# Subtracting a layer norm's mean on VectorE, and taking hi products first, in a two-path decoder trunk

## What was changed

The eight subtractions of a layer norm move from GpSimd to VectorE: three ahead of its wait for RS, the others one behind each scaled tile. ScalarE squares the mean first and copies it second. A fresh unit takes, for each tile, the products with the H part (by WH and WL) for both column halves, waiting for XH alone, and then those with the L part.

```diff
-            def layer_norm(n):                                    # GpSimd
-                pool.wait_ge(mean_copied, 2 * n + 1)
-                for d in range(KT):
-                    pool.tensor_tensor(X[:, d, :], X[:, d, :], MEAN[:, :], ALU.subtract).then_inc(off_ready, 1)
-
-            layer_norm(0)
...
                     for k in range(nk):                           # TensorE, fresh unit
-                        pe.wait_ge(fresh[0], fresh[1] + k + 1)
-                        for c in range(2):
-                            for w, a, n in ((WH, xh, 0), (WH, xl, 1), (WL, xh, 2)):
-                                for h in range(2):
-                                    mm = pe.matmul(PS[:, base + 2 * c + h, 0:HALF], w[:, r, k, c * P:c * P + P],
-                                                   a[:, k0 + k, h * HALF:(h + 1) * HALF],
-                                                   start=(first and k == 0 and n == 0),
-                                                   stop=(last and k == nk - 1 and n == 2))
-                            if k == nk - 1:
-                                mm.then_inc(half_done, 1)
+                        for part, pairs in enumerate((((WH, xh), (WL, xh)), ((WH, xl),))):
+                            pe.wait_ge(fresh[part], fresh[2] + k + 1)
+                            for c in range(2):
+                                for n, (w, a) in enumerate(pairs):
+                                    for h in range(2):
+                                        mm = pe.matmul(PS[:, base + 2 * c + h, 0:HALF], w[:, r, k, c * P:c * P + P],
+                                                       a[:, k0 + k, h * HALF:(h + 1) * HALF],
+                                                       start=(first and k == 0 and part == 0 and n == 0),
+                                                       stop=(last and k == nk - 1 and part == 1))
+                                if part and k == nk - 1:
+                                    mm.then_inc(half_done, 1)
...
-                pair(0, (xl_ready, KT * ln))
+                pair(0, (xh_ready, xl_ready, KT * ln))
...
             def layer_norm(n, next_units=None):                   # ScalarE
                 squares(n, 7)
                 act.wait_ge(mean_ready, n + 1)
-                act.activation(halves(MEAN[:, :]), PS[:, 4:6, 0:HALF], ACT.Copy, scale=1.0 / D).then_inc(mean_copied, 1)
                 act.wait_ge(sqa_ready, 6 * n + 6)
                 act.activation(halves(MSQ), PS[:, 4:6, 0:HALF], ACT.Square, scale=1.0 / D).then_inc(mean_copied, 1)
+                act.activation(halves(MEAN[:, :]), PS[:, 4:6, 0:HALF], ACT.Copy, scale=1.0 / D).then_inc(mean_copied, 1)
...
             def layer_norm(n, next_units=None):                   # VectorE
-                dve.wait_ge(mean_copied, 2 * n + 2)
+                def off(d):
+                    dve.tensor_tensor(X[:, d, :], X[:, d, :], MEAN[:, :], ALU.subtract).then_inc(off_ready, 1)
+
+                dve.wait_ge(mean_copied, 2 * n + 1)
                 dve.wait_ge(sqm_done, n + 1)
                 dve.scalar_tensor_tensor(halves(RS[:, :]), PS[:, 6:8, 0:HALF], 1.0 / D, halves(MSQ), ALU.mult, ALU.subtract
                                          ).then_inc(rs_ready, 1)
+                dve.wait_ge(mean_copied, 2 * n + 2)
+                for d in range(3):
+                    off(d)
                 dve.wait_ge(rs_ready, 3 * n + 3)
                 for d in range(KT + 1):
                     if d < KT:
                         dve.wait_ge(off_ready, KT * n + d + 1)
                         dve.scalar_tensor_tensor(X[:, d, :], X[:, d, :], LNG[:, n, d:d + 1], RS[:, :],
                                                  ALU.mult, ALU.mult).then_inc(scaled, 1)
+                    if d + 3 < KT:
+                        off(d + 3)
                     if d >= 1 and n < 5:
                         dve.wait_ge(xh_ready, KT * (n + 1) + d)
...
```

More of the change, by code:

```diff
@@ L531, in _ @@
             store_state(RH - 1, 7)
-            for n in (1, 2, 3):
-                layer_norm(n)
             pool.wait_ge(half_done, 2 * UB["q"])
@@ L577, in _ @@
                                  ).then_inc(wp_ready, 1)
-            for n in (4, 5):
-                layer_norm(n)
             for d in range(0, KT, 2):
@@ L636, in plain @@
                     unit(UB[stage] + j, j % 2, UK, 0, XH, XL, True, True, (ready, base + j) if base + j else None,
-                         (xl_ready, KT * 4) if stage == "q" and j == 0 else None)
+                         (xh_ready, xl_ready, KT * 4) if stage == "q" and j == 0 else None)
             def bias_line():
@@ L666, in outs @@
                              (res_done, i * 2 + (4 * ln + j // 3)),
-                             (hl_ready, FT * n + k0) if fresh and j < 3 else None,
+                             (hh_ready, hl_ready, FT * n + k0) if fresh and j < 3 else None,
                              mid=ln if fresh and j == 3 else None)
@@ L726, in head_unit @@
                     unit(h * 6 + (UB["ret_in"] + j), j % 2, UK, 0, XH, XL, True, True,
-                         None if fresh else (free[0], h * 2 + free[1]), (xl_ready, KT) if fresh else None)
+                         None if fresh else (free[0], h * 2 + free[1]), (xh_ready, xl_ready, KT) if fresh else None)
                 for j in range(4):
@@ L806, in _ @@
                          (res_done, i + 4) if i else (g_ready, 2 * RH),
-                         (og_lo, UK * r) if i == 0 else None, mid=1 if i == 1 and r == 0 else None)
+                         (og_hi, og_lo, UK * r) if i == 0 else None, mid=1 if i == 1 and r == 0 else None)
             layer_norm(1)
@@ L937, in _ @@
             for j in range(4):
-                unit(UB["o"] + j, j % 2, UK, 0, HH, HL, True, True, (res_done, 4 * 4 + j), (og_lo, 4 * RH) if j == 0 else None,
+                unit(UB["o"] + j, j % 2, UK, 0, HH, HL, True, True, (res_done, 4 * 4 + j), (og_hi, og_lo, 4 * RH) if j == 0 else None,
                      mid=4 if j == 1 else None)
```

## What the kernel has to compute

```
def layer_norm(x, g, b):
    mu = mean(x); var = mean((x - mu)**2)
    return (x - mu) * rsqrt(var + eps) * g + b
def post_norm(x, fx, g, b):
    return layer_norm(alpha * x + fx, g, b)
for l in range(2):
    x = post_norm(x, 0.5 * swiglu(x, ffn_w_in[l, 0], ffn_w_out[l, 0]), ...)
    h = retention_mixer(x, ...) if l == 0 else diff_mixer(x, ...)
    x = post_norm(x, h, ...)
    x = post_norm(x, 0.5 * swiglu(x, ffn_w_in[l, 1], ffn_w_out[l, 1]), ...)
```

## Baseline

| | |
|---|---|
| time, median of 3 runs (lowest to highest) | 2626.66 us (2621.71 to 2629.72) |
| the profiled execution: its own time, its span | 2625.21 us, 2623.4 us |
| mean granted TensorE clock | 0.972 |
| busy: TensorE, VectorE, ScalarE, GpSimd | 94%, 39%, 31%, 6% of the span |
| idle of TensorE in fresh units (L612) that ended with a tile of XL from a layer norm | 50.3 us in 15 waits |
| GpSimd's subtraction L460 | 48 operations, mean 1511 ns |
| first layer norm, 399 to 419 us: busy TensorE, VectorE, ScalarE, GpSimd; granted clock | 10.58, 13.74, 10.25, 11.83 us; 0.74 |

### One profiled run, no edit

How to read it: one execution, slowest core, us unless ns; L and a number is a source line. 1 busy time by engine, 2 the same in 40 slices (tenths; PEclk the granted TensorE clock), 3 DMA queues, 4 the chain that set the end, 5 groups by cost and what they waited for, 6 DMA issues and landing times.

```text
span 2623.4 us, 45493 instructions
## 1 busy us (share of the span) xinstructions
PE 2458.0 (94%) x19455; PEld 2278.2 (87%) x19455; DVE 1026.0 (39%) x1185; ACT 823.4 (31%) x1031; POOL 145.3 (6%) x199
## 2 busy tenths in 40 slices
PE   8999998999999698999998999998998878999995
PEld 8999998787877398999998999998786468999995
DVE  3233335244343545333334333334125766333243
ACT  4232123344444414222224222223113443322222
POOL 1000002010110101000001000002000001000002
PEclk9999999999999899999999999999999989999998
DMA  5422222262644321222222222222797821222220
GB/s 166 129 90 86 89 89 101 73 213 102 199 139 145 137 97 65 96 85 90 89 89 81 80 96 96 89 89 75 277 349 289 297 99 65 83 94 96 79 94 38
DMA packets 62149, 317.01 MB, mean 121 GB/s; under 512 B 7674, under 2 KB 7722, under 8 KB 40530
## 3 DMA queue, kind: packets, MB, share of 16 engines
q1 hardware_dynamic: 45506, 258.00, 28.2%
q0 software_dynamic: 16528, 57.35, 6.9%
HBM read 287.37 MB, written 27.95 MB: 120 GB/s over the span
## 4 chain that ended last, share of the span: by engine, by line
PE 56%; DVE 5%; ACT 1%; issue 1%; DMA 1%; SPq 1%; POOL 0%; DVEq 0%; ACTq 0%; POOLq 0%
PE PS L627 46%; PE PS L612 6%; DVE X L1308 1%; PE PS L919 1%; PE PS L824 1%; DVE SS L1641 1%; DVE ST L1644 1%; PE PS L675 1%; DMA KPG<-cache_kt 1%; DVE XL L1312 1%; PE PS L882 0%; PE PS L910 0%; SPq L412 0%; PE PS L934 0%; DVE SS L1656 0%
## 5 line engine op out<-in xcount | busy, mean ns | idle before, releaser
L1244 DVE TENSOR_TENSOR WL<-WR,WH 128x2048 fp32r<-128x2048 f32 x184 | 421.5, 2291 | 936.9 <-ACT WH L953 932.0
L627 PE MATMUL PS<-XH,WH 128*128 128x260 f32 x3776 | 763.1, 283 | 1.1 <-DVE HF L1348 0.6
L627 PE MATMUL PS<-XH,WL 128*128 128x260 f32 x3776 | 760.9, 283 | 0.0
L627 PE MATMUL PS<-XL,WH 128*128 128x260 f32 x3776 | 759.6, 283 | 0.0
L627 PEld LDWEIGHTS PS<-XH,WH 128*128 128x128 f32 x3776 | 581.9, 188 | 10.3 <-issue 9.2
L627 PEld LDWEIGHTS PS<-XH,WL 128*128 128x128 f32 x3776 | 582.1, 188 | 0.0
L627 PEld LDWEIGHTS PS<-XL,WH 128*128 128x128 f32 x3776 | 580.6, 188 | 0.0
L953 ACT ACTIVATE WH<-WR 128x2048 fp32r<-128x2048 f32 x184 | 351.1, 1908 | 453.9 <-PE PS L627 313.7
L627 PE MATMUL PS<-HH,WH 128*128 128x260 f32 x1344 | 272.6, 284 | 1.9 <-DVE X L1253 1.9
L627 PE MATMUL PS<-HH,WL 128*128 128x260 f32 x1344 | 270.2, 282 | 0.0
L627 PE MATMUL PS<-HL,WH 128*128 128x260 f32 x1344 | 269.7, 282 | 0.0
(11 more groups left out here) (227 smaller groups left out, 2026.7 us busy)
## 6 DMA issues: line engine op xcount, KB each, us to landing
WR<-w_in SPq DMA_DIRECT2D x88, 1024.0 KB, 4.9
WR<-w_out SPq DMA_DIRECT2D x32, 1024.0 KB, 4.9
WR<-w_ret_in SPq DMA_DIRECT2D x24, 1024.0 KB, 5.0
SB<-state POOLq DMA_DIRECT2D x32, 512.0 KB, 5.4
state_s<-SB POOLq DMA_DIRECT2D x32, 512.0 KB, 7.3
PG<-cache_kt SPq DMA_DIRECT2D x32, 512.0 KB, 5.0
KPG<-cache_kt SPq DMA_DIRECT2D x32, 512.0 KB, 7.6
PG<-cache_v SPq DMA_DIRECT2D x32, 512.0 KB, 5.1
```

What stands on the lines that cost most here:

```text
L627: mm = pe.matmul(PS[:, base + 2 * c + h, 0:HALF], w[:, r, k, c * P:c * P + P], a[:, k0 + k, h * HALF:(h + 1) * HALF], start=(first and k = ...
L1244: dve.tensor_tensor(WL[:, r, :, :], WR[:, r, :, :], WH[:, r, :, :].bitcast(F32), ALU.subtract).then_inc(lo_ready, 1)
```

## Forecast, written ahead of the run

TensorE, busy for 94% of the span, was taken as the bound, with only its idling behind six layer norms winnable: 12.0 + 1.7 + 0.5 = 14.2 us off 2626.66, so 2612.5 us expected, between 2606 and 2620.

## Timing with the edit

Change in run time: -0.65%.

The kernel takes 2606.32 us after the change (median of 5 runs, 2604.9 to 2609.23) against 2626.66 before; the ratio is 0.9935, with a 95% interval of 0.9921 to 0.9949, so 13 to 21 us are gone. The profiled execution has a span of 2604.5 us, 18.9 less than before. The pages, before and after, have GpSimd's work halved and VectorE's unchanged in sum: its operations were longer before by as much as the 48 subtractions cost it now.

The account below looks back on a forecast made before the run.

Parts of the forecast that it names:

- GpSimd's interference goes, at the price of five subtractions in VectorE's chain: Layer norms feeding TensorE: 21 VectorE operations at about 0.70 put WL at 420.1, not 422.49; 2.4 us each, 12.0 for five.
- VectorE's chain to WL sets the pace in all five layer norms that feed a projection: After a layer norm, TensorE's second unit waits for WL (from 422.49 in the first), so VectorE's chain from the scale decides.
- Hi products first: Fresh units after layer norms: TensorE starts near 407, but the second unit still waits for WL, so nothing further is gained.
- The last layer norm gives 1.7 us: Last norm: 13 operations at 0.70 take 9.1 us in place of 10.56; with the earlier RS, 1.7 us gained.
- The risk that TensorE's clock stays low through the whole first unit: First units after five layer norms: waits keep the clock low, each ends 3.1 us later, about 2640 us; slower 0.04.
- The other fresh units: Fresh units not behind layer norms, together with the kernel's first unit: perhaps 0.5 us gained.

## Review

### Why the prediction was right in sign and came out short in size

The main cause of the gain is that GpSimd no longer runs beside VectorE in a layer norm. While GpSimd subtracted, VectorE's scale and XL operations took up to 1.8 us; without it they take 0.75, and eight more operations at 0.69 still leave shorter the chain of VectorE that begins in each layer norm with RS (the variance) and ends with WL (the low part of the weights of the second unit of the projection behind it). With the subtraction and the copies moved but the old order of products, the kernel took 2612.51 us against 2622.9 before in the same runs, a ratio of 0.9952 (0.9937 to 0.9967); with GpSimd put back to work on a scratch tile of its own, the changed kernel rose from 2606.32 to 2634.51 us (one run). The timeline of the kernel after has, in its first layer norm, a subtraction and a scale of VectorE:

```profile
407.17 0.69 DVE L1290 TENSOR_TENSOR X<-X,ACC 128x520 f32<-128x520 f32 x1
...
408.45 0.75 DVE L1304 SCALAR_TENSOR_TENSOR X<-X,LNG,ACC 128x520 f32<-128x520 f32 x1
```

The scale takes 0.75 us and the subtraction 0.69, where before, with GpSimd running, two scales in a row took 3.53. The Trainium skill, in "SBUF — State Buffer", section "Who interferes with whom", states that a VectorE instruction with two SBUF inputs contends with a GpSimd instruction that reads SBUF, and one with at most one SBUF input, outside the 2-port modes, does not. This case's traces agree on both: scale, subtraction and XL read two tiles from SBUF and were slowed (1.35 us with GpSimd on the scratch tile), while the RS operation, which reads one tile and PSUM, took 0.70 us with GpSimd running (402.33 before the change, 402.32 with the scratch tile) and 0.70 without it.

The forecast was 14.2 us off the time before; the medians differ by 20.3, and the ratio stands for 17 (13 to 21).

- **GpSimd's interference goes, at the price of five subtractions in VectorE's chain: right, and under-sized.** The forecast took 0.70 us an operation and so 14.7 us from the first scale to WL; 14.01 were measured. An operation is busy for 0.69 to 0.76 us, but the next begins 0.61 to 0.68 after the start of the one before (405.21, 405.89, 406.50): the chain goes by the distance between starts. WL ends 22.38 us after the start of the RS operation before, and 19.65 after; with the 0.18 that RS starts sooner (0.3 was forecast for the exchanged copies), this is 2.9 us a layer norm and not 2.4.
- **VectorE's chain to WL sets the pace in all five layer norms that feed a projection: wrong for the kernel before.** It was read in the first one only, from a wait of 0.26 us of the second unit's weight load. In all five TensorE's own first unit ended behind WL, by the profile's modelled ends 0.3 us in the first and 0.5 to 1.2 in the others, and the longer TensorE stayed at the lower clock (0.50 to 0.51 of full speed, for 3.9, 4.7, 5.5, 6.4 and 5.9 us), the later the second unit started: 22.80, 22.95, 23.41, 23.74 and 23.56 us after RS. The forecast counted from the first, so its baseline was too early by 0.5 us on average.
- **Hi products first (those with XH, which do not wait for XL) give nothing beyond this: wrong, and this step failed.** It holds only as long as WL comes last. By itself, with GpSimd still subtracting, the new order gave 2621.8 us against 2622.9, within the noise (0.9980 to 1.0005): the second unit then waited for WL, or for ScalarE to read the first unit's sums, which this order completes later. But with VectorE's chain shortened and the old order kept, TensorE's first unit came last, and the second unit started 1.03 us later than with the full change, in each of five layer norms: 5.2 us of the 6.6 by which the spans of the two differ (2611.1 and 2604.5). The times of whole runs bear this out less sharply: they were taken at different times, and the ratios to the kernel before, 0.9952 (0.9937 to 0.9967) and 0.9935 (0.9921 to 0.9949), are 4.5 us apart with intervals that overlap. With the new order TensorE starts 5.02 us after RS in place of 6.82, so that 1.8 us of its stretch at the lower clock lie where it would have been waiting for the first XL, and it finishes the first unit 0.5 us or more ahead of the second unit's start. Counted to the second unit, the two parts give 12.4 us (subtraction), 2.9 (order) and 17.6 together: each needs the other for the last 2.3.
- **The last layer norm gives 1.7 us: right, and a little under-sized.** 2.05 were measured from RS to the last issue of the output, and RS came 0.18 sooner, 2.2 in all.
- **The risk that TensorE's clock stays low through the whole first unit: it did not happen.** In the first layer norm after, the granted clock is 0.51 from 406.90 to 412.50 and 1.00 from there to 421.10.
- **The other fresh units (the kernel's first unit, and those of the feed-forward outputs and the mixers) give 0.5 us: wrong in part.** The time to the first RS is 0.47 us shorter, with the 0.18 in it. But at the outputs of the feed-forward parts the first column half is released later, and TensorE waits 4.5 us for X in place of 1.9; from the second unit to the next RS each of three feed-forward parts takes 375.7 us in place of 375.4. The mixers move more: 571.61 in place of 573.87 us with the retention, 378.36 in place of 375.81 with the attention. At the retention the granted clock was 0.66 from 475.70 to 480.70 before and 1.00 from 472.20 to 477.20 after; in the attention it was 1.00 from 2031 to 2060 before and 0.89 from 2016 to 2046 after. No run here asked for the cause. From the second units to the next RS the change so costs 1.2 us in all; with the 0.47 gained ahead of the first RS, the 17.6 and the 2.05, that makes the 18.9 of the span.

### What to carry to other kernels

Work on GpSimd is not free while VectorE is on the critical path, as here with operations that read two tiles from SBUF: compare the busy time of one and the same VectorE operation with and without GpSimd running, and if it doubles, taking the work over can be cheaper than sharing it. When two engines' chains end within a microsecond of each other, shorten both: here the shorter chain of VectorE alone left TensorE's first unit to end last, and TensorE's earlier start alone moved the second unit by only 0.58 us. Read the terms of a sum in several instances of a stage, and the price of a chain from start to start.

### What the runs showed of the hardware

Side by side the two engines went operation by operation: GpSimd's subtraction took 1.26 us while VectorE ran nothing but RS (two in 2.52 at 401.96) and 1.72 beside VectorE (three in 5.17 at 1802.39), and VectorE's operations then began 1.70 us apart. With the shorter scratch operation, 1.25 us on average, VectorE's were 1.27 apart. So VectorE did about one operation for each of GpSimd's, and what it paid went with the length of GpSimd's operation and not with its own: the scales, 0.75 us without GpSimd, and the subtractions, 0.69, both took 1.35 beside the scratch operation.
